# Another order of the row buffers for the last u gathers, later one-hot groups on VectorE, and dense sums added and stored during the last gathers

### What is the reference?

```python
def _peer_block(x, ln_g, w_q, sub_keys, peer_u, peer_v):
    h = _rms(x, ln_g)
    q = (h @ w_q).reshape(b, s_len, PEER_HEADS, 2, PEER_QUERY_DIM // 2)
    sc = jnp.einsum('bshpd,hpkd->bshpk', q, sub_keys)
    s_top, i_top = lax.top_k(sc, PEER_TOPK)
    ...                                   # pairs, second top_k -> e_idx, gate
    def expert_block(args):               # 128 tokens, 128 experts each
        hh, ii, gg = args
        act = jnp.einsum('tkd,td->tk', peer_u[ii], hh)
        w = gg * jax.nn.gelu(act)
        return jnp.einsum('tk,tkd->td', w, peer_v[ii])
    return x + out
```

### What does the change do?

The last 64 u gathers use the same buffers in another order, and only buffer 10 waits for all dots up to n = 191 at its first use; 8 and 9 no longer do. VectorE's one-hot groups stand five dots later, those of the last 16 excepted; the weighting of the second tile's first part stands after eight dots more. The dense sums are added before the 233rd of the 256 gathered adds, and stored first; each token tile's gathered half is stored when its own last add is done. `NB` is 2 and `BW` is 512, as the dense product has it.

```diff
-HALF = D // 2
+HALF = GCOLS = D // 2
+NB, BW = 2, CW
+DENSE_ADDS = 232
...
-ROW_SLOT = ([n % NG for n in range(SLOTS + 64)] + [(4, 5, 6, 7, 8, 9, 10)[n % 7] for n in range(32)]
-            + [(6, 7, 8, 9, 10)[n % 5] for n in range(32)])
+ROW_SLOT = ([n % NG for n in range(SLOTS + 64)] + [(8, 9, 4, 5, 6, 7, 10)[n % 7] for n in range(32)]
+            + [(6, 7, 10, 8, 9)[n % 5] for n in range(32)])
...
     if q < NWG:
-        return SLOTS + 12 + 15 * (q // 4) // 2
+        return SLOTS + 17 + 15 * (q // 4) // 2
     if q < NWG + 16:
-        return SLOTS + 76 + (q - NWG) * 5 // 4
+        return SLOTS + 81 + (q - NWG) * 5 // 4
     return SLOTS + 108 + (q - NWG - 16) * 9 // 4
...
-            sp.wait_ge(vgathered, TT * SLOTS)
             for t in range(TT):
-                sp.dma_start(out[0, t * P:(t + 1) * P, 0:HALF], xa[:, t, 0:HALF]).then_inc(stored, 16)
+                sp.wait_ge(dense_out, NB * (t + 1))
+                sp.dma_start(out[0, t * P:(t + 1) * P, GCOLS:D], xa[:, t, GCOLS:D]).then_inc(stored, 16)
             for t in range(TT):
-                sp.wait_ge(dense_out, 2 * t + 2)
-                sp.dma_start(out[0, t * P:(t + 1) * P, HALF:D], xa[:, t, HALF:D]).then_inc(stored, 16)
+                sp.wait_ge(vgathered, TT * (SLOTS - 1) + t + 1)
+                sp.dma_start(out[0, t * P:(t + 1) * P, 0:GCOLS], xa[:, t, 0:GCOLS]).then_inc(stored, 16)
...
-                    if k >= NG and ROW_USE[n] == 0:
+                    if n == SLOTS + 64:
                         pool.wait_ge(diag_made, len(ON_PE))
+                    if k == NG + 2 and ROW_USE[n] == 0:
                         pool.wait_ge(dotted, direct(SLOTS + 64))
...
                 if g == GROUPS + 9:
+                    dots(g, 1)
                     weigh(1, 0)
+                    continue
...
             for n in range(TT * SLOTS):
+                if n == DENSE_ADDS:
+                    for t in range(TT):
+                        for b in range(NB):
+                            dve.wait_ge(dense_done, NB * t + b + 1)
+                            o = xa[:, t, GCOLS + b * BW:GCOLS + (b + 1) * BW]
+                            V.tensor_tensor(o, ps[:, NB * t + b, 0:BW], o, ALU.add).then_inc(dense_out, 1)
                 add_gathered(n)
-            for t in range(TT):
-                for b in range(2):
-                    dve.wait_ge(dense_done, 2 * t + b + 1)
-                    ...
```

More of the change, by code:

```diff
@@ L1359, in _ @@
             for n in range(TT * SLOTS):
-                add_gathered(n)
-            for t in range(TT):
-                for b in range(2):
-                    dve.wait_ge(dense_done, 2 * t + b + 1)
-                    o = xa[:, t, HALF + b * CW:HALF + (b + 1) * CW]
-                    V.tensor_tensor(o, ps[:, 2 * t + b, :], o, ALU.add).then_inc(dense_out, 1)
+                if n == DENSE_ADDS:
[4 more added lines that the diff above has]
+                            V.tensor_tensor(o, ps[:, NB * t + b, 0:BW], o, ALU.add).then_inc(dense_out, 1)
+                add_gathered(n)
         @block.tensor
```

### What does the profiler show before the change?

How to read it: one execution, slowest core, us unless ns; L and a number is a source line. 1 busy time by engine, 2 the same in 40 slices (tenths; PEclk the granted TensorE clock), 3 DMA queues, 4 the chain that set the end, 5 groups by cost and what they waited for, 6 DMA issues and landing times.

```text
span 2152.9 us, 20563 instructions
## 1 busy us (share of the span) xinstructions
PE 1730.2 (80%) x7556; PEld 1402.1 (65%) x7556; DVE 1502.3 (70%) x2113; ACT 726.9 (34%) x1278; POOL 731.3 (34%) x528
## 2 busy tenths in 40 slices
PE   6999999999999988898688843343226999999970
PEld 5888877888888876787678733332224666666650
DVE  5556344555565655489999988999897666666678
ACT  5444445555554544201223229883231000000000
POOL 0000000000000000055566686667475446444456
PEclk9999999999999999999899975555558999999995
DMA  7555444655565554298999999989697999999998
GB/s 242 181 195 177 146 137 148 223 181 193 195 234 179 193 192 149 93 410 349 389 421 420 421 421 374 406 348 422 274 390 275 410 409 408 409 409 409 409 373 335
DMA packets 185668, 643.24 MB, mean 299 GB/s; under 512 B 23138, under 2 KB 23778, under 8 KB 151906
## 3 DMA queue, kind: packets, MB, share of 16 engines
q0 software_dynamic: 74944, 408.45, 47.3%
q1 hardware_dynamic: 108418, 233.42, 30.3%
q10 hardware_dynamic: 2208, 0.07, 0.1%
HBM read 639.80 MB, written 2.10 MB: 298 GB/s over the span
## 4 chain that ended last, share of the span: by engine, by line
PE 43%; DVE 21%; DMA 21%; POOL 6%; ACT 5%; issue 3%; DVEq 0%; ACTq 0%; POOLq 0%
PE ps L1390 34%; DMA late<-in_peer_v,rope 17%; DVE late L1271 11%; POOL late L432 6%; PE ps L1604 3%; DMA late<-in_peer_u,mask 3%; DVE resid L1352 2%; PE ps L1643 1%; ACT att L831 1%; DMA gains<-in_ln_mix_g 1%; ACT stage L831 1%; PE ps L1423 1%; ACT normed L787 1%; ACT att L838 1%; DVE att L1321 1%
## 5 line engine op out<-in xcount | busy, mean ns | idle before, releaser
L1390 PE MATMUL ps<-weight_parts,rowsT_parts 128*128 128x512 f32 x3264 | 757.3, 392 | 1.4 <-DVE rowsT_parts L1135 1.4
L1390 PEld LDWEIGHTS ps<-weight_parts,rowsT_parts 128*128 128x128 f32 x3264 | 612.6, 189 | 130.1 <-issue 1.8
L883 DVE TENSOR_TENSOR weight_parts<-weight_ring,weight_parts 128x1024 fp32r<-128x1024 f32 x272 | 331.1, 1224 | 338.2 <-ACT weight_parts L479 337.3
L1690 PE MATMUL ps<-normed,late 128*128 128x512 f32 x1024 | 439.8, 592 | 0.7 <-ACT late L806 0.7
L479 ACT ACTIVATE weight_parts<-weight_ring 128x1024 fp32r<-128x1024 f32 x272 | 286.9, 1061 | 374.2 <-PE ps L1390 371.6
L1690 PEld LDWEIGHTS ps<-normed,late 128*128 128x128 f32 x1024 | 302.3, 295 | 137.7 <-ACT late L806 0.9
L1271 DVE CUSTOM_DVE_ANT_0 late<-late,normed 128x2048 f32<-128x2048 f32 x159 | 359.2, 2288 | 20.8 <-DMA late<-in_peer_u,mask 12.6
L432 POOL DMA_INDIRECT late<-in_peer_v,rope x256 | 271.7, 1061 | 251.5 <-DVE resid L1352 227.1
L432 POOL DMA_INDIRECT late<-in_peer_u,expert_idx x128 | 209.2, 1635 | 247.7 <-DVEq L1211 114.9
L432 POOL DMA_INDIRECT late<-in_peer_u,mask x128 | 242.9, 1897 | 119.2 <-DVE tri L1271 86.3
L1352 DVE SCALAR_TENSOR_TENSOR resid<-late,tri,resid 128x1024 f32<-128x1024 f32 x128 | 164.4, 1285 | 88.8 <-DMA late<-in_peer_v,rope 88.8
(11 more groups left out here) (232 smaller groups left out, 1265.7 us busy)
## 6 DMA issues: line engine op xcount, KB each, us to landing
weight_ring<-in_w_in SPq DMA_DIRECT2D x88, 1024.0 KB, 4.9
normed<-in_peer_v SPq DMA_DIRECT2D x128, 512.0 KB, 6.8
weight_ring<-in_w_out SPq DMA_DIRECT2D x16, 1024.0 KB, 5.0
weight_ring<-in_w_peer_q SPq DMA_DIRECT2D x13, 1024.0 KB, 6.1
weight_ring<-in_w_mkv SPq DMA_DIRECT2D x8, 1024.0 KB, 4.9
weight_ring<-in_w_fox_up SPq DMA_DIRECT2D x8, 1024.0 KB, 5.0
weight_ring<-in_w_ret_up SPq DMA_DIRECT2D x8, 1024.0 KB, 5.1
weight_ring<-in_w_mq SPq DMA_DIRECT2D x4, 1024.0 KB, 5.1
```

The lines of the kernel that those rows point to most:

```text
L883: V.tensor_tensor(ws[:, 1, n % NRING], raw[:, n // 2 % NRING, n % 2 * KU:(n % 2 + 1) * KU], ws_hi[:, n % NRING], ALU.subtract).then_inc(lo ...
L1390: ins = T.matmul(ps[:, 2 * par + t, :], hTs[:, rp, k0 + KU * i + kk, t * P:(t + 1) * P], ws[:, wp, n % NRING, kk, :], start=i == 0 and kk ...
L1690: ins = T.matmul(ps[:, 2 * t + b, :], wide0[:, i // 64, :, i % 64] if t == 0 else wide1[:, :, i], vdense[i % NVD][:, b * CW:(b + 1) * CW], ...
```

### How fast was the old version?

| what | value |
|---|---|
| median of 3 runs | 2152.52 us (2146.89 to 2157.95) |
| the profiled execution | 2154.72 us, its span 2152.9 us |
| busy in the span | PE 1730.2 us (80%), DVE 1502.3 us (70%), ACT 726.9 us (34%), POOL 731.3 us (34%) |
| first u gather of the second tile after the 192nd, last u gather issued | 1436.38 us, 1615.65 us |
| VectorE busy, 1380 to 1400 us | 14.90 of 20 us |
| DMA busy share, 1420 to 1440 us / 1520 to 1540 us | 0.69 / 0.19 |
| DMA busy share, 1460 to 1520 us / 1700 to 2000 us | 0.99 to 1.01 / 1.03 |
| PE busy, 1700 to 2000 us | 300 of 300 us, granted clock 1.00 |
| VectorE and DMA, 2100 to 2153 us | 42.49 of 53 us busy; DMA busy share 0.89 |
| VectorE's dot of one row buffer | 2.29 us, one-hot group about 1.7 us |
| 512 KB gather's add on VectorE | 1.28 us |

### Did it help?

Run time went down by 1.1%.

The changed kernel took 2124.93 us (median of 4 runs, 2122.45 to 2133.04), the kernel before 2150.05 us beside it: a ratio of 0.9886 with a 95% interval of 0.9864 to 0.9908, or 19.8 to 29.2 us less. The profiled execution took 2133.04 us, its span was 2131.2 us, against 2152.9 us before.

A forecast was written before the change was run, and what follows sets the result against it. Between 1380 and 1645 us VectorE sets the pace where one-hot groups stand between dots, the gathers elsewhere. Savings of 8, 4 and 1 us sum to 13 us: 2152.5 - 13 = 2139.5 us, range 2129 to 2151 us.

The forecast's parts named there:

- The step that failed: Longest wait for spreads, 9.9 us, placed after the last dot, where nothing changes; later groups and gather 192 together 4 us.
- The other wait for a spread: Between 1380 and 1400 us VectorE, busy 14.90 of 20 us, waited for TensorE; later groups should spare part of it.
- Gather 224: Main term: GpSimd's 18.00 us hole closes as gathers 224 to 228 wait for the dot seven back; 8 us saved.
- Gather 192: Second term: the 9.94 us hole goes, buffers 8 and 9 filled at once; 4 us together with later groups.
- The end: Dense adds and last stores move forward, about 3 us, but disturb the last gathers; 1 us taken.
- What sets the end: After the u stage PE and DMA stay busy, so its gain moves the end by the same amount.
- The way to end slower: Late wide matrix holds up VectorE on five-buffer ring, adds cost last gathers 2.5 us: about 2156 us; slower, chance 0.08.

### Why was the prediction wrong: the largest wait was put in the wrong place?

The prediction was 2139.5 us, 13 us less, with 2129 to 2151 us as the range; measured were 2124.93 us, 25.1 us less. The direction was right and the size half of it.

**The main cause.** The larger part is the later one-hot groups. Dot n is VectorE's dot product with the rows of gather n, and the second tile's begin with dot 128. With the later groups alone the kernel took 2139.86 us against 2152.2 us (ratio 0.9948, 0.9931 to 0.9965), and by its profile 14.3 us less from the first dot of the second tile to the end. Before the change VectorE came to its first group, ahead of dot 140, at 1299.5 us and waited 9.89 us; at its fifth it waited 5.10 us. ScalarE was late: it copies rows for 7.66 us before its own first group, and VectorE's group needs the buffer of one of ScalarE's groups back. With 5.75 us of copies left out, the wait fell by 5.77 us; the 4.12 us left pass while ScalarE makes its first two groups and TensorE spreads the second. Ahead of the 5.10 us wait the timeline has copies of 5.74 us too, which no run left out. Five dots more ahead of the group are 5 x 2.21 = 11 us of work that VectorE can do in that time, so the first wait is gone, and the other is 2.14 us in the changed kernel. With the groups put back in the changed kernel it took 2142.11 us against 2151.28 us (ratio 0.9960, 0.9942 to 0.9978, where the whole change has 0.9886), and by the profile it lost 15.6 of the 25.1 us.

**The step that failed.** The prediction said of the longest wait for TensorE's spreads, 9.9 us, that it lay after the last dot, "where nothing changes", and took 4 us for what later groups and the 9.94 us for which GpSimd stood idle ahead of gather 192 bring together. The later groups alone brought 14.3 us by the profile. The wait lay at 1299.5 to 1309.4 us, just before the first group that the change moves. After the last dot VectorE's waits around the one-hot groups are 1.00, 0.80 and 0.61 us, both before and after, and only the last of them is for TensorE. The other wait for a spread that the prediction named, between 1380 and 1400 us, it had in the right place (5.10 us). The list of waits gives a total and a longest, and no place. A look at VectorE's timeline at the first moved group, or at the window from 1300 to 1320 us, where VectorE was busy for 10.59 of 20 us, would have shown it.

**Gather 224.** It was said that gather 224 waited for a dot two gathers back and would wait for one seven back, worth 8 us. The mechanism and the size hold: with the new buffer order alone the kernel took 2144.54 us against 2152.2 us (ratio 0.9969, 0.9951 to 0.9987), the gain, 9.3 us by the profile, arises between dots 222 and 236, and the waits for rows there fell from 10.5 to 1.8 us. The DMA share from 1520 to 1540 us rose from 0.19 to 0.65 in the changed kernel.

**Gather 192.** That it could go out at once was right: its wait of 9.94 us became none. With the order alone it brought 2.9 us at dot 204 and nothing at dot 222, as VectorE waited 3.1 us for rows in between. GpSimd had needed 9.43, 5.75 and 3.54 us for gathers 206 to 208, and about 1.9 us for those just ahead of them. The same three were as long with the new order, the early sums and the old places of the groups, and no gather from 101 on took over 3.3 us in the other six profiles. With the later groups as well, the changed kernel is 4.1 us ahead of the one with later groups alone at both dots: the two parts help each other here. One reason is that VectorE, coming earlier, had waited 4.1 us for rows between dots 192 and 204 with the old order, and 1.8 us with the groups in their old places. Why the three gathers were long, and why only without the later groups, stays open.

**The end.** The prediction took 1 us, since the stores move forward by about 3 us and the adds and 1 MB of stores disturb the last gathers. With this alone the kernel took 2150.45 us (ratio 0.9990, 0.9966 to 1.0013), which fits 1 us and also none. The offset is in the traces and is about as large as the saving: after the last gathered add the time fell from 7.0 to 3.1 us in the changed kernel, while from the 232nd gathered add to the last one the five profiled kernels with the sums behind took 33.8 to 34.7 us and the three with the sums moved forward took 36.2 to 38.5 us.

**What sets the end.** That a gain in the stage of the u gathers reaches the end was right: 22.3 us at the last dot, 25.1 us at the end. The 2.8 us between them lie within the 3.4 us by which the eight profiles differ behind the last dot, so no part of the change can be given them.

**The way to end slower.** The prediction feared that the later groups make the wide matrix finish late and hold VectorE up on the five-buffer ring. That did not come: dots 236 to 255 took 50.8 us before and after.

**The way to look.** The Trainium skill (Perfetto Trace Analysis, section Optimization Strategy) advises to find the gaps on the engine that one optimizes for and the instruction whose semaphore update ends each of them. The traces bear this out, followed back over two engines: the instruction that ended the 9.89 us gap was TensorE's spread, 2.08 us long, and the cause was one engine further back, in the 11.07 us for which TensorE itself waited for ScalarE.

### What carries over to other kernels?

Before pricing instructions that move, find each of them in the timeline and read the wait in front of it; a list of waits by line doesn't say where its longest one stands. When one engine's part of shared work waits for another's, look at what the other does just before its first part: there a later place for the waiting engine's part can be worth nearly the whole wait, as long as it has other work to do (here 13.5 us less of such waits and 14.3 us of time). When buffers are given up from a ring, order the last uses so that the distance between two uses of a buffer stays that of the ring; a distance of two in a ring of seven emptied the queue here (DMA share 0.19 over 20 us, where it was 0.65 with a distance of seven).

### What did the runs show that was not expected?

The eight profiles already differ by 7.4 us where no kernel was changed: dot 128 began between 1266.0 and 1273.4 us, while from there to dot 136 all of them took 20.6 us, and the four kernels with the old groups and full copies agree at dot 188 to 0.1 us (163.8 us). So counting from a common instruction just ahead of the change resolves tenths of a microsecond there in one profile each, where the timed medians of 7 to 28 runs have intervals of 7 to 10 us. It gets coarser further on: kernels with the same code differ by up to 1.2 us at dots 204 to 255, and from the last dot to the end the eight lie 3.4 us apart. Nor does it do away with the doubt where profile and times differ: with the first tile's groups alone moved it is 14.9 us less by the profile and at most 8.6 us by the interval.

TensorE was named as the releaser of waits while it was busy for 8.00 of 20 us (1300 to 1320 us, granted clock 0.50, the 1.2 GHz level) and ScalarE for 18.05; it passed ScalarE's delay on.
